# Splitting an output projection by heads, with its blocks between the sample states of the last head

**Profiler page.** The page is one execution under the profiler, slowest core; times in us unless marked ns, Lnnn a source line. Parts: engine busy times, 40 slices in busy tenths (PEclk is TensorE's granted clock), DMA queues, the critical chain, the costliest instruction groups (busy, mean ns, idle before and its releaser), DMA issues.

```text
span 1901.1 us, 31986 instructions
## 1 busy us (share of the span) xinstructions
PE 1748.5 (92%) x12950; PEld 1541.7 (81%) x12950; DVE 875.5 (46%) x1515; ACT 584.7 (31%) x847; POOL 214.4 (11%) x229
## 2 busy tenths in 40 slices
PE   5899987787899999999999999999969799999997
PEld 3889643456899999997988878798639799999997
DVE  2599565633533233234616546337453533333334
ACT  2332333222432222122324424324322432222222
POOL 1000464302000000001001101001120100000001
PEclk7899886787999999999999999999978999999998
DMA  8455454646435435523222717325732133233321
GB/s 287 154 174 166 125 169 140 196 157 200 144 89 182 165 95 167 166 74 92 84 89 87 222 52 216 101 78 164 263 133 78 50 95 98 87 91 89 89 69 54
DMA packets 288199, 248.87 MB, mean 131 GB/s; under 512 B 9128, under 2 KB 239944, under 8 KB 288079
## 3 DMA queue, kind: packets, MB, share of 16 engines
q1 hardware_dynamic: 262868, 173.97, 30.4%
q0 software_dynamic: 15824, 58.99, 8.9%
q10 hardware_dynamic: 9395, 14.36, 2.2%
HBM read 224.05 MB, written 23.70 MB: 130 GB/s over the span
## 4 chain that ended last, share of the span: by engine, by line
PE 82%; DVE 6%; POOL 3%; ACT 3%; issue 3%; DMA 2%; ACTq 2%; SPq 0%; POOLq 0%; DVEq 0%
PE product L799 60%; PE product L814 5%; PE job L1285 2%; POOL sqa L2353 2%; PE job L696 2%; PE job L690 1%; PE job L1268 1%; PE job L965 1%; PE job L729 1%; PE job L1171 1%; PE job L1260 1%; PE job L953 1%; POOL prod L2383 1%; PE job L772 1%; DVE rstd L1795 1%
## 5 line engine op out<-in xcount | busy, mean ns | idle before, releaser
L799 PE MATMUL product<-H_hi,w_lo 128*128 128x260 f32 x2368 | 674.9, 285 | 3.0 <-ACT gate L1317 2.9
L799 PE MATMUL product<-H_lo,w_hi 128*128 128x260 f32 x2368 | 669.5, 283 | 0.0
L799 PE MATMUL product<-H_hi,w_hi 128*128 128x260 f32 x2368 | 669.1, 283 | 0.0
L799 PEld LDWEIGHTS product<-H_hi,w_lo 128*128 128x128 f32 x2368 | 446.3, 188 | 16.3 <-issue 14.2
L799 PEld LDWEIGHTS product<-H_hi,w_hi 128*128 128x128 f32 x2368 | 446.9, 189 | 0.0
L799 PEld LDWEIGHTS product<-H_lo,w_hi 128*128 128x128 f32 x2368 | 446.5, 189 | 0.2
L1765 DVE TENSOR_TENSOR w_lo<-raw,w_hi 128x1024 fp32r<-128x1024 f32 (+2 forms) x236 | 277.1, 1175 | 167.3 <-ACT w_hi L1317 166.3
L1317 ACT ACTIVATE w_hi<-raw 128x1024 fp32r<-128x1024 f32 (+2 forms) x236 | 236.4, 1008 | 239.3 <-PE product L799 186.1
L799 PE MATMUL product<-G_hi,w_lo 128*128 128x260 f32 x912 | 262.3, 288 | 5.1 <-DVE G_lo L1769 2.6
L799 PE MATMUL product<-G_lo,w_hi 128*128 128x260 f32 x912 | 260.3, 285 | 0.0
L799 PE MATMUL product<-G_hi,w_hi 128*128 128x260 f32 x912 | 260.2, 285 | 0.0
(11 more groups left out here) (324 smaller groups left out, 2122.6 us busy)
## 6 DMA issues: line engine op xcount, KB each, us to landing
spare<-in_ada_w POOLq DMA_DIRECT2D x24, 1024.0 KB, 9.2
raw<-in_w_in_odd SPq DMA_DIRECT2D x48, 512.0 KB, 3.8
raw<-in_w_ffn_gate SPq DMA_DIRECT2D x44, 512.0 KB, 3.9
raw<-in_w_ffn_up SPq DMA_DIRECT2D x44, 512.0 KB, 3.7
kp<-in_cache_k SPq DMA_DIRECT2D x64, 256.0 KB, 3.0
raw<-in_w_ffn_down SPq DMA_DIRECT2D x32, 512.0 KB, 4.1
st<-in_state_ret POOLq DMA_DIRECT2D x28, 512.0 KB, 4.3
out_ret_sample<-st POOLq DMA_DIRECT2D x28, 512.0 KB, 5.2
```

The costliest lines, as they stand in the source:

```text
L799: mm = pe.matmul(Gp[slot][:, c, 0:CH], w[:, j, k, :], x[:, k, cols], start=k == 0 and p == 0, stop=k == kt - 1 and p == 2)
```

**Timings so far.**

- median of 3 runs: 1906.6 us (1900.07 to 1906.63)
- the profiled execution: 1902.94 us, span 1901.1 us
- TensorE busy: 1748.5 us, 92%
- VectorE busy: 875.5 us, 46%
- ScalarE busy: 584.7 us, 31%
- GpSimd busy: 214.4 us, 11%
- mean granted TensorE clock: 0.941

**Reference program.**

```python
z = h @ W['w_in_odd'][o]                      # q, k, v, g
r, S = _retention(q, k, v, s0, chunk)         # prompt; and per sample with its own state
r = _group_norm(r.reshape(B, L, nv), RET_HEADS) * W['ret_norm_g'][o]
out = (jax.nn.silu(g) * r) @ W['w_out_odd'][o]   # (T, 2048) @ (2048, 1024)
x = x + g1 * out
```

**Modification.** The output projection has three parts instead of two. Part 0 (head 0, 4 k tiles, 8 blocks) runs behind head 2. Part 1 (heads 1 and 2, 8 k tiles, 8 blocks) runs in the round h = RH: six blocks between the sample states, two behind them. Part 2 (head 3, 4 k tiles, 8 blocks) runs last. The late modulation rows are computed in one piece between parts 1 and 2, in job banks instead of the product banks, and turned in front of the last FFN. ScalarE writes head 3's G_hi only when part 1 is done. The tail of the last head on VectorE is spread over more steps.

```diff
-def out_start(pair):
-    return head_start(2 + pair) + HEAD_BLOCKS
+def out_start(part):
+    return head_start(2) + HEAD_BLOCKS if part == 0 else head_start(RH - 1) + HEAD_BLOCKS + KD * (part - 1)
...
# TensorE
-            def late_step(q):
-                if q in LATE_HALVES:
-                    x = LATE_HALVES[q]
-                    pe.wait_ge(late_loaded[x], 16)
-                    if x == 0:
-                        pe.wait_ge(slot_act, runs[("head", RH - 1)][0] + HEAD_BLOCKS)
-                    ada_half(Gp[x // 2][:, 0, :], x % 2, late[:, x]).then_inc(late_used, 1)
-                if q in LATE_TURNS:
-                    ada_turn(LATE_TURNS[q])
+            def late_pair():
+                for g in (ADA_LATE, ADA_LATE + 1):
+                    bank = open_job(("adr", g))
+                    for half in range(2):
+                        x = 2 * (g % 2) + half
+                        pe.wait_ge(late_loaded[x], 16)
+                        mm = ada_half(bank, half, late[:, x])
+                    close(mm)
+            def out_beside(i):
+                base_a, base_d = runs[("out", 1)]
+                n = out_start(1) + i
+                if i == 0:
+                    pe.wait_ge(g_ready, 27 + 5 * (RH - 1))
+                pe.wait_ge(lo_ready, n + 1)
+                slots_free(base_a, base_d + i - 1)
+                product(n % 4, n % 2, KD, G_hi, G_lo, 4).then_inc(block_done, 1)
...
                     if h < RH:
                         head_block(h, q)
+                    elif q < OUT_BESIDE:
+                        out_beside(q)
...
                 if h > 0:
                     sum_parts(h - 1)
+                if h == RH:
+                    for i in range(OUT_BESIDE, KD):
+                        out_beside(i)
...
-                if h in (2, RH):
-                    pair = 0 if h == 2 else 1
-                    pe.wait_ge(g_ready, 27 + 10 * (pair + 1))
-                    run(("out", pair), out_start(pair), 2, KD, G_hi, G_lo, "D")
+                if h == 2:
+                    pe.wait_ge(g_ready, 27 + 5)
+                    run(("out", 0), out_start(0), 2, 4, G_hi, G_lo, "D")
+            late_pair()
+            pe.wait_ge(g_ready, 27 + 5 * RH)
+            run(("out", 2), out_start(2), 2, 4, G_hi[:, 4:8], G_lo[:, 4:8], "D")
...
# ScalarE
                 elif q == 3:
+                    if h == RH - 1:
+                        act.wait_ge(block_done, out_start(2))
                     for e in range(4):
                         act.wait_ge(ret_gated, 4 * h + e + 1)
                         n.up(f(G_hi[:, 4 * (h % 2) + e, :], GS[:, e, :], ACT.Copy), ghi_ready)
...
# VectorE, h == RH
+                        if q < OUT_BESIDE:
+                            lo(out_start(1) + q + 2)
+                            update(q, out_start(1) + q, mod_at(1, 2), tail_upd)
                         if query_at(h, q) is not None:
                             add_row(h - 1, query_at(h, q))
-                        tail(h - 1, q)
-                        if q in LATE_TURNS:
-                            ada_mod(LATE_TURNS[q])
+                        if q < 2:
+                            tail(h - 1, q)
+                        elif q < 5:
+                            gate_last(q)
...
+                if h == RH:
+                    for i in range(OUT_BESIDE, KD):
+                        lo(out_start(1) + i + 2)
+                        update(i, out_start(1) + i, mod_at(1, 2), tail_upd)
+                    tail(h - 1, 3)
```

More of the change, by code:

```diff
@@ L57 @@
 N_OUT_EVEN = 20
-N_FFN = (36, 168)
+N_FFN = (36, 176)
 N_ODD = 104
-N_BLOCKS = 236
+N_BLOCKS = 244
 HEAD_BLOCKS = 12
@@ L71 @@
 ADA_BEHIND = {4: 4, 7: 5, 10: 6, 13: 7, 16: 8, 18: 9}
-LATE_HALVES = {0: 0, 1: 1, 3: 2, 5: 3}
-LATE_TURNS = {4: ADA_LATE, 7: ADA_LATE + 1}
+OUT_BESIDE = 6
 QB_AT = {1: 2, 3: 3, 5: 4, 7: 5, 9: 6, 11: 7}
@@ L145, in query_at @@
     return state_at(h, q)
-def out_start(pair):
-    return head_start(2 + pair) + HEAD_BLOCKS
+def out_start(part):
+    return head_start(2) + HEAD_BLOCKS if part == 0 else head_start(RH - 1) + HEAD_BLOCKS + KD * (part - 1)
 def k_tiles(n):
     if N_OUT_EVEN <= n < N_FFN[0]:
+        return 4
+    if out_start(0) <= n < out_start(0) + KD or out_start(2) <= n < out_start(2) + KD:
         return 4
@@ L246, in psum_jobs @@
                 jobs += [(("rv", h - 1, c), "D") for c in range(2)]
-            if h == RH and q in LATE_TURNS:
-                jobs += [(("ada", LATE_TURNS[q]), "D")]
         if h < RH:
@@ L266, in psum_jobs @@
                 jobs += [(("so", h, e), "D")] if early else []
-    jobs += norm(3) + norm(4)
+    jobs += [(("adr", g), "A") for g in (ADA_LATE, ADA_LATE + 1)]
+    jobs += norm(3) + [(("ada", g), "D") for g in (ADA_LATE, ADA_LATE + 1)] + norm(4)
     for f in range(2):
@@ L542, in build @@
         late_loaded = [sem(f"late_loaded{i}") for i in range(4)]
-        late_used, late_taken = sem("late_used"), sem("late_taken")
         lg_loaded, dec_loaded = sem("lg_loaded"), sem("dec_loaded")
@@ L627, in build @@
             + [x for t, (_, n) in enumerate(THIRDS) for x in ((("gu", 0, t), n, n), (("dn", 0, t), 0, KD))]
-            + [(("head", h), HEAD_BLOCKS, 0) for h in range(3)] + [(("out", 0), 0, KD), (("head", 3), HEAD_BLOCKS, 0), (("out", 1), 0, KD)]
+            + [(("head", h), HEAD_BLOCKS, 0) for h in range(3)] + [(("out", 0), 0, KD), (("head", 3), HEAD_BLOCKS, 0)]
+            + [(("out", 1), 0, KD), (("out", 2), 0, KD)]
             + [x for t, (_, n) in enumerate(THIRDS) for x in ((("gu", 1, t), n, n), (("dn", 1, t), 0, KD))]
@@ L634, in build @@
         N_ROW_LOADS, G_FFN = 13, (5, 47)
-        X_BEFORE = (0, 8, 32, 48, 72)
+        X_BEFORE = (0, 8, 32, 56, 80)
         L_OF = (0, 0, 1, 1)
@@ L644, in ada_rows @@
             if g >= ADA_LATE:
-                return dec[:, :]
+                return RVN[:, g % 2, :]
             return (rows_early if g < ADA_FIRST else rows_mid if g < ADA_EVEN else rows_norm)[:, g % 2, :]
@@ L723, in ada_turn @@
                 bank = open_job(("ada", g))
[L724 to L727, removed]
+                wait_emptied(pe, ("adr", g))
                 for j in range(4):
@@ L782, in norm @@
                     ada_pair(ADA_EVEN if i == 1 else ADA_NORM)
+                elif i == 3:
+                    turn_pair(ADA_LATE)
             norm(0)
@@ L791, in _, with product @@
             ada_turn(ADA_FIRST - 1)
-            def product(j, slot, kt, hi, lo):
+            def product(j, slot, kt, hi, lo, first=0):
                 for c in range(2):
@@ L798, in product @@
                         for p, (w, x) in enumerate(((w_lo, hi), (w_hi, lo), (w_hi, hi))):
-                            mm = pe.matmul(Gp[slot][:, c, 0:CH], w[:, j, k, :], x[:, k, cols],
+                            mm = pe.matmul(Gp[slot][:, c, 0:CH], w[:, j, k, :], x[:, (first + k) % KD, cols],
                                            start=k == 0 and p == 0, stop=k == kt - 1 and p == 2)
@@ L1233, in _ @@
                         over_features("rv", h - 1, (0, 2))
-                    if h == RH:
-                        late_step(q)
                 if h == 0:
@@ L1683, in _ @@
                         n.up(o, slot_act)
-                    if h > 0:
+                    elif q < OUT_BESIDE:
+                        ahead(out_start(1) + q + 2)
+                    if h > 0 and (h < RH or q < 3):
                         tail(h - 1, q)
[L1686 to L1694, removed]
                 if h == RH:
+                    ahead(out_start(2))
                     root_rows(h - 1)
-                if h == RH:
+                    ahead(out_start(2) + 1)
+                    tail(h - 1, 3)
+                    take_pair(ADA_LATE)
                     for q in range(KD):
-                        ahead(out_start(1) + q + 2)
+                        ahead(out_start(2) + q + 2)
                     break
@@ L1836, in modulate, with update @@
                         scale(k + 2)
-            def update(m, n_block, part):
+            def update(m, n_block, part, spare_upd=None):
                 g = part + m
+                upd = (spare_upd or (upd_s[:, 0, :], upd_s[:, 1, :]))[m % 2]
                 dve.wait_ge(block_done, n_block + 1)
@@ L1845, in update @@
                     n.own(x_ready, back=1)
-                n.up(v.tensor_tensor(upd_s[:, m % 2, :], src[:, 0, 0:NB], mod[:, g, 1:9], ALU.mult), dve_step)
+                n.up(v.tensor_tensor(upd, src[:, 0, 0:NB], mod[:, g, 1:9], ALU.mult), dve_step)
                 v.scalar_tensor_tensor(X[:, m, NB:CH], src[:, 0, NB:CH], mod[:, g, 0:1], X[:, m, NB:CH],
@@ L1851, in update @@
                 n.own(dve_step)
-                n.up(v.tensor_tensor(X[:, m, 0:NB], X[:, m, 0:NB], upd_s[:, m % 2, :], ALU.add), x_ready)
+                n.up(v.tensor_tensor(X[:, m, 0:NB], X[:, m, 0:NB], upd, ALU.add), x_ready)
             rstd_parts(0)
@@ L2108, in ffn @@
                 modulate(i)
+                if layer == 1:
```

(34 more changed lines are left out.)

**After the run.** The edit saved 1.2% of the run time.

The changed kernel takes 1883.65 us, median of 4 runs (1879.86 to 1887.95), against 1906.51 us before (4 runs, 1900.07 to 1906.63). The ratio is 0.9883, 95% interval 0.9859 to 0.9907: faster by 1.2%. Timed once more, beside the experiments, the ratio was 0.9902 (0.9886 to 0.9919). The profiled execution took 1887.95 us with a span of 1886.1 us; TensorE is busy 1751.7 us (93%) and the mean granted clock is 0.939. Before these were 1748.5 us (92%) and 0.941. TensorE does the same work, in a shorter span.

What follows compares the result with a forecast made beforehand. The prediction took TensorE to bound the kernel. With the last stretch no longer than before at about 95 us, the gain was 21 to 24 us behind head 2 less small waits, giving 1885 us, range 1877 to 1897.

Steps and rivals of the forecast that it cites:

- The main cause: End of the odd mixer: for 43.8 us TensorE does only small jobs, busy 26.7 us at a granted clock of 0.72.
- Where it shows: Behind head 2: only 192 of 384 products stay there, 23 us less.
- The last stretch: Last retention product to end of output projection: 91 us re-summed at full clock, about 95 us with waits, no longer than before.
- the late modulation rows: In the last stretch, now in the open: four pieces at 1.4 us, 5.5 us together.
- a state's share of a round: In the last stretch: six state rounds at 1.3 us each, 8 us together.
- The waits: On top of the 91 us: second norm product about 2.5 us; head 3's G_lo some 6 us behind block 7, mostly hidden.
- The step that failed: End of the account: the gain is what left the place behind head 2, 21 to 24 us less the small waits.
- The rival: Sample-state rounds: VectorE chains each to 10 us instead of 7.1, costing 20 to 25 us; 1907 us or above; no separate chance.

**Why the prediction was right, and the term it left out.**

The forecast was 1885 us (1877 to 1897) and the kernel took 1883.65 us. Point by point:

- **The main cause.** The forecast: TensorE, the bound everywhere else, was busy only 26.7 of 43.8 us, and at a lower clock, while the last head's sample states went through, and blocks of the output projection put there cost little. This is what the time came from. With the split kept but all eight middle blocks behind the sample states, the kernel took 1906.8 us, as before the change (ratio 1.0015); with six of them between the states it took 1884.8 us beside it. The round lasts 38.1 us with no block and 51.3 us with six, though these are 34.8 us of products: 21.6 us are saved. Some 16 of them are waits that the blocks fill (19.3 us with none, 3.5 with six), and some 6 are the other jobs of the round at the higher clock (18.7 us of TensorE's time with none, 12.7 with six).
- **Where it shows.** The forecast put the gain behind head 2, where half of the products leave: 23 us. Measured: 22.9 us (157.52 to 134.59), and 23.5 us in a second execution. This alone is no gain, since the same products come back at the end: with no block between the states the place behind head 2 was shorter by 22.5 us too, and the rest of the mixer longer by 17.9 us.
- **The last stretch.** From the last retention product to the end of the output projection the forecast was about 95 us, no shorter than the 95.5 of before. It took 91.0 us, and 91.2 in the second execution. Two terms were too large: the late modulation rows, forecast as four pieces of 1.4 us, took 3.64 us in one piece, and a state's share of a round was 1.1 us, not 1.3. The price of 1.4 us was read from a piece of 1.36 us that began at half clock; at the full clock a group of four of these matmuls starts every 0.43 us, and the kernel has eight groups. The waits were near the forecast: 2.4 us before the second group-norm product (2.5 forecast), 0.9 us for head 3's G_lo, and 1.1 us before the summing, which it had not named; together 4.4 us, where its sum leaves 4. The first of them is where it was expected: VectorE did the update of the second block, then the sum of squares that the product reads, which ended at 1384.05, and the product started at 1384.15. In the kernel with no block between the states the same wait was 6.0 us.
- **The step that failed.** The forecast ended its account at the last product of the projection: "the gain is what left the place behind head 2: 21 to 24 us less the small waits". It took what follows as unchanged. But the wait before the next norm grew from 1.06 to 6.23 us, and the norm's eight matmuls, which then ran at a granted clock of 0.50, took 3.8 us instead of 2.0. These 5.2 and 1.8 us are nearly all of the 7.2 us by which the path from the end of the projection into the FFN grew. The turns of the late rows, put there too, cost nothing: TensorE does them (1467.56 to 1470.99) under VectorE's reciprocal and waits 4.5 us for H_lo behind them. The cause is that the last part's blocks are half as long (2.9 us instead of 5.8), while ScalarE's squares of X wait in its queue behind the weight split that the sixth block of the part releases: they started 4.7 us before the end of the projection, where they had started 10.5 us before it. With six squares moved between the weight splits the kernel took 1878.8 us, 6.0 us less than the changed kernel beside it, and the wait fell to 0.52 us.
- **Why the number held all the same.** The missing +7.2 us and the stretch that was 4 us shorter than forecast offset each other in part: -22.9 - 4.4 + 7.2 = -20.1 us by the traces, against -21.6 forecast. That is luck: the two errors have nothing to do with each other.
- **The rival.** It said that VectorE would chain every round to 10 us. The rounds of the third to the fifth block take 6.96 us or less (start to start, 1388.05 to 1395.01), and VectorE is busy 35.8 us of 51.0 in the stretch. From the third block to the last state's query TensorE did not wait; in the program each block needs the update of the block two before it and not of the last.
- **The clock.** Part of the gain is that TensorE no longer falls to its lower clock: the granted clock of the round was 0.58 with no block, 0.86 with three and 0.97 with six. The filling is the larger share, as the first point says, but no run has the one without the other. In the kernel before, the late rows took 6.9 us in four pieces, three of them wholly or mostly at the lower level, against 3.64 us after. Products started 0.22 us apart at the lower level and 0.121 us apart at the full one, and the first microseconds at the lower one cost 2 us of the 48.6 us of the projection's run (46.4 for the same 384 matmuls behind head 2). The Trainium skill, TensorE: Matmul & The Clock Gate, section "Wait — 56ns, not 53.3ns?", gives back-to-back matmuls a distance of their columns over 1.2 GHz when cold and over 2.4 GHz plus 2.5 ns when warm. For 260 columns that is, as an estimate, 0.217 and 0.111 us: the cold one agrees, and the warm one measured here is 9% longer.

**What to carry to other kernels.**

Where the bounding engine idles through a chain of small dependent steps, move into the chain products whose inputs are ready long before; split a matmul by its contraction, so that only the part that needs the last result stays behind it. Price the filling by the round with and without it (here 13 us for 35 us of products), and expect the later blocks to bring no more than the first (three blocks brought 13.4 us and the next three 9.0 us by the traces, 11.2 and 10.8 us by the times). Then follow the account past the moved work: shorter blocks at its end leave the side engines less time for what comes next, and a job that stands behind the last weight split in an in-order queue becomes the new wait.

**What the runs showed of the hardware.**

The late rows' 32 matmuls of 32 output rows and 512 columns each took 3.64 us in one piece. They come in groups of four that write different partitions and start within 0.05 us of each other; the next group starts 0.43 us later at the full clock and 0.85 us later at half clock.

A small operation on VectorE with both inputs in SBUF lasted until GpSimd's add was over when it met one. In the changed kernel, the last two updates of the 8 sample columns of X:

```profile
1455.74 0.16 DVE L1865 TENSOR_TENSOR X<-X,upd_s 128x8 f32<-128x8 f32 x1
...
1458.61 1.03 DVE L1865 TENSOR_TENSOR X<-X,upd_s 128x8 f32<-128x8 f32 x1
```

and GpSimd at that time:

```profile
1454.45 1.29 POOL L2396 TENSOR_TENSOR sqa<-sq 128x520 f32<-128x520 f32 x1 [40.30 <-ACT sq L1331]
1458.33 1.28 POOL L2396 TENSOR_TENSOR sqa<-sqa,sq 128x520 f32<-128x520 f32 x1
```

The update at 1455.74 starts as GpSimd's first add ends. The one at 1458.61 starts inside the add that runs from 1458.33 to 1459.61, and ends at 1459.64. It is so in all six traces: 23 updates of this kind met an add and took 0.31 to 1.03 us, and each ended 0.02 to 0.03 us after the add. The other 497 met none, or the last 0.1 us of one, and took 0.15 to 0.16 us. With ScalarE's squares moved between the weight splits, GpSimd's adds come earlier, the last of these updates (at 1457.64) meets none, and it takes 0.15 us.
